# Issuing engine of the DMA transposes, order of evacuations, and place of the pool-map products in a fused streaming-encoder layer

### Which function is being tuned?

```python
D_MODEL, SEQ, D_FF, CHUNK, MEM_LEN = 1024, 4096, 2816, 64, 256
x = x + 0.5 * rms_norm(swiglu(rms_norm(x, ffn1_pre_g), ffn1_w_in, ffn1_w_out), ffn1_post_g)
h = rms_norm(x, mix_pre_g)
q, k, v, g_out, f_low, p_in, xq, gates = split(h @ w_in)
# A: gated linear attention, state carried over chunks of 64 frames
state = d_c[..., None] * state + einsum('bhck,bhcv->bhkv', k_c, v_c); o = einsum('bhck,bhkv->bhcv', q_c, state)
y_a = (rms_norm(o) * silu(g_out)) @ w_up_gla
# B: trailing means over 2/4/8/16 frames minus the frame, a 128x128 map per group, then a projection
y_b = (einsum('bsgc,gcd->bsgd', mixed, w_pool) * pool_scale) @ w_up_pool
# C: softmax attention of xq into 256 memory tokens, 4 heads
y_c = memory_cross_attention(xq, rms_norm(mem), w_mem_kv) @ w_up_xattn
gt = sigmoid(gates)
x = x + rms_norm((gt[0] * y_a + gt[1] * y_b + gt[2] * y_c) @ w_o, mix_post_g)
x = x + 0.5 * rms_norm(swiglu(rms_norm(x, ffn2_pre_g), ffn2_w_in, ffn2_w_out), ffn2_post_g)
y = rms_norm(x, final_g)
```

### What does the change do?

SP issues every DMA transpose (turn), in the middle of its sequence of weight stores and gain loads, and ACT's issues are taken out. The fold moves from the second half (h == 1) to the first half (h == 0) of its groups, for PE and ACT alike. In the mixer, PE projects value block (1, 1) ahead of scores(3) and reads memory block 3 only after the key transposes; ACT copies value (1, 1) ahead of exps(3), and copies the first two key blocks one at a time and ahead of attended(3). The uses at which weights are stored change too: the first two chunks of w1_in at the first use instead of the second, up_gla and its gates at the second instead of the fourth, the pool's gates at the third instead of the second.

```diff
--- before.py
+++ after.py
@@ -243,12 +243,10 @@
         def kept_at(slab):
             name, _, _, c0, _ = slab
             if name in ("w1_in", "w2_in"):
-                return 1 if c0 % DFF < (12 if name == "w1_in" else 4) * 128 else 0
-            if name == "up_gla" or name == "w_in" and 4112 <= c0 < 5136:
-                return 3
-            if name == "up_xattn" or name == "w_in" and c0 >= 6160:
+                return 1 if (2 if name == "w1_in" else 0) <= c0 % DFF // 128 < (12 if name == "w1_in" else 4) else 0
+            if name == "up_xattn" or name == "w_in" and c0 >= 5136:
                 return 2
-            if name == "w_in" and (c0 >= 5136 or c0 in (1536, 512, 2048, 2560)):
+            if name == "up_gla" or name == "w_in" and (c0 >= 4112 or c0 in (1536, 512, 2048, 2560)):
                 return 1
             return 0
 
@@ -341,6 +339,14 @@
                 s = n % NX
                 sp.wait_ge(dve_done, V["final", n // NB, n % NB])
                 sp.dma_start(out=y[n * 128:(n + 1) * 128, :], in_=xres[:, s, :]).then_inc(y_out[s], 16)
+
+            def turn(stage, u, blocks):
+
+                c0 = (u % 2) * U
+                for b in blocks:
+                    sp.wait_ge(dve_done, V["hb", stage, u, b])
+                    sp.dma_start_transpose(out=hT[:, :, c0 + b * 128:c0 + (b + 1) * 128], in_=hbuf[:, b, :]).then_inc(
+                        hT_in[u % 2][b], 16)
 
             stored = [0]
 
@@ -398,12 +404,29 @@
                 load_gain(gain_no(m, "pre_mix"))
                 load_gain(gain_no(m, "post_mix"))
                 first += ffn[0]
+                keep_weights(first)
+                if by_dma("mix", 2 * m):
+                    turn("mix", 2 * m, range(NB))
+                keep_weights(first + 3)
+                load_gain(gain_no(m, "pre2"))
+                turn("mix", 2 * m + 1, (0, 1))
+                keep_weights(first + 4)
+                turn("mix", 2 * m + 1, (2,))
+                keep_weights(first + 5)
+                turn("mix", 2 * m + 1, (3,))
                 keep_weights(first + 12)
-                load_gain(gain_no(m, "pre2"))
                 load_gain(gain_no(m, "post2"))
+                keep_weights(first + 25)
+                turn("ffn2", 2 * m, (0, 1))
+                keep_weights(first + 26)
+                turn("ffn2", 2 * m, (2,))
+                keep_weights(first + 27)
+                turn("ffn2", 2 * m, (3,))
                 first += 44
                 keep_weights(first + 4)
                 load_gain(gain_no(m, "final"))
+                if by_dma("ffn2", 2 * m + 1):
+                    turn("ffn2", 2 * m + 1, range(NB))
                 if m + 1 < ntiles:
                     load_gain(gain_no(m, "pre1_next"))
                 first += ffn[1]
@@ -610,7 +633,7 @@
                             keys(6)
                         else:
                             values(6)
-                    if kv and h == 1 and g in (4, 5) and jj in (2, 3):
+                    if kv and h == 0 and g in (4, 5) and jj in (2, 3):
                         slab[0] = ib + 1
                         fold(g - 4, 2 * jj - 4, 6)
                 slab[0] = no[len(no) - 1][1] + 1
@@ -829,11 +852,11 @@
                 pe.wait_ge(*slot_fill(iv))
                 after("v", u, 0, 0)
                 project_t(2, wv, 0, "v", 0, 1)
+                after("v", u, 2, 0)
+                project_t(4, wv, 1, "v", 1, 1)
                 after("v", u, 1, 0)
                 after("av", u, 0)
                 scores(3, 1, 0)
-                after("v", u, 2, 0)
-                project_t(4, wv, 1, "v", 1, 1)
                 read_memory(1, 6)
                 after("Pe", u, 2)
                 after("v", u, 3, 0)
@@ -856,7 +879,6 @@
                 project(2, wk, 2, "k", 2)
                 project(0, wk, 3, "k", 3)
                 P["slab used", ik] = P.n
-                read_memory(3, 3)
 
 
                 wg, ig = [None], [None]
@@ -868,7 +890,7 @@
                     if c == 0:
                         pe.wait_ge(dve_done, V["kT", u, 0])
                     elif c == 1:
-                        after("kt", u)
+                        after("kt", u, 1)
                     else:
                         after("sg", u, c - 2)
                     project(4 + c % 2, wg[0], c % 4, "g", c)
@@ -905,7 +927,8 @@
                 after("av", u, 2)
                 keys_t(0, 5)
                 keys_t(1, 7)
-                after("kt", u)
+                read_memory(3, 3)
+                after("kt", u, 0)
                 update(0)
                 for c in range(7):
                     if c == 0:
@@ -998,13 +1021,6 @@
                 act.activation(out=dst[:, :, c0 + b * 128:c0 + (b + 1) * 128],
                                in_=psum16(bank).rearrange("p (c t) -> p c t", c=8), func=AF.Copy).then_inc(
                     act_done, A.tick("hT", stage, u, b))
-
-            def transpose_in(stage, u, b):
-
-                c0 = (u % 2) * U
-                act.wait_ge(dve_done, V["hb", stage, u, b])
-                act.dma_start_transpose(out=hT[:, :, c0 + b * 128:c0 + (b + 1) * 128], in_=hbuf[:, b, :]).then_inc(
-                    hT_in[u % 2][b], 16)
 
             def dumped():
 
@@ -1105,7 +1121,7 @@
                                 act.activation(out=Vt[:, blk, :], in_=psb[6 + blk][:], func=AF.Copy).then_inc(
                                     act_done, A.tick("Vt"))
                         jj = j - groups(f)[g][0]
-                        if h == 1 and g in (4, 5) and jj in (2, 3):
+                        if h == 0 and g in (4, 5) and jj in (2, 3):
                             at = [n for n, slab in enumerate(plan) if slab == ("up_pool", 0, 4, (g - 4) * 512, 512)][0]
                             for gg in (2 * jj - 4, 2 * jj - 3):
                                 act.wait_ge(pe_done, P["fold", g - 4, gg])
@@ -1124,9 +1140,7 @@
                         if i == 4:
                             rstd_x("final", u1 - 2, 0, 4, 1)
                     for b in trailing(kv, f, i):
-                        if by_dma(st, u1):
-                            transpose_in(st, u1, b)
-                        else:
+                        if not by_dma(st, u1):
                             evac_hT(st, u1, b, (base + 6 + b % 2) % 8, hT, U)
 
             def ffn_out(m, f):
@@ -1156,9 +1170,7 @@
                         square_out(st, u1, 0, b)
                     if more:
                         for b in (b0, b0 + 1):
-                            if by_dma(nxt, un):
-                                transpose_in(nxt, un, b)
-                            else:
+                            if not by_dma(nxt, un):
                                 evac_hT(nxt, un, b, out_bank(st, 1, b), hT, 0)
                 if f == 2 and more:
                     for b in range(NB):
@@ -1198,9 +1210,6 @@
                     act.activation(out=la[:, b, :], in_=la[:, b, :], func=AF.Ln, bias=1.0).then_inc(
                         act_done, A.tick("sp", u, b))
 
-                def next_hT(b):
-                    transpose_in(nx, un, b)
-
                 def exps(b, b0, b1):
                     act.wait_ge(dve_done, V["nmax", u, b])
                     if b:
@@ -1262,38 +1271,35 @@
                 pooled(0, 0)
                 pooled(1, 5)
                 pooled(2, 3)
-                next_hT(0)
                 exps(1, 6, 7)
                 pooled(3, 4)
                 probs(0, 1)
                 value(0, 0, 2)
                 value(1, 0, 0)
-                next_hT(1)
                 exps(2, 5, 3)
                 value(2, 0, 4)
                 attended(0, 1)
                 value(3, 0, 7)
                 probs(1, 6)
                 value(0, 1, 2)
-                next_hT(2)
+                value(1, 1, 4)
                 exps(3, 1, 0)
-                value(1, 1, 4)
                 attended(1, 6)
                 value(2, 1, 7)
                 probs(2, 5)
                 value(3, 1, 2)
                 decays()
                 mult(0)
-                next_hT(3)
                 attended(2, 5)
                 mult(1)
                 probs(3, 3)
                 mult(2)
                 mult(3)
+                act.wait_ge(pe_done, P["kt", u, 0])
+                for b in range(2):
+                    act.activation(out=kt[:, b, :], in_=psum16((4 + 5) % 8)[:, b * 512:(b + 1) * 512], func=AF.Copy).then_inc(
+                        act_done, A.tick("kt", u, b))
                 attended(3, 3)
-                act.wait_ge(pe_done, P["kt", u, 0])
-                act.activation(out=kt[:, 0:2, :].rearrange("p b d -> p (b d)"), in_=psum16((4 + 5) % 8), func=AF.Copy).then_inc(
-                    act_done, A.tick("kt", u))
 
                 def state_copy(c):
 
```

### What does the profiler show before the change?

One profiled execution on the slowest core, in us unless ns is written; L12 is line 12 of the kernel. 1 busy time (PEld: TensorE's weight loads), 2 busy tenths in 40 slices (PEclk: granted clock), 3 DMA queues, 4 the chain that ended last, 5 costly groups with the idle time before them and its releaser, 6 DMA issues.

```text
span 3246.9 us, 46188 instructions; the slowest of 8 cores (3216.4 to 3246.9 us)
## 1 busy us (share of the span) xinstructions
PE 3129.0 (96%) x15656; PEld 1457.3 (45%) x15656; DVE 1366.6 (42%) x1926; ACT 1187.2 (37%) x2371; POOL 465.3 (14%) x537
## 2 busy tenths in 40 slices
PE   6989999999899999999999999999999999999998
PEld 2434444444444444444444444444444444444443
DVE  2214657421421475741152166664133227575313
ACT  4214636321421363631241155553134126373313
POOL 1011414100000040400000022210000003030000
PEclk8999999999999999999999999999999999999999
DMA  9899999977982567583253354444145154434323
GB/s 172 148 174 222 138 203 156 175 165 140 230 218 83 173 142 183 135 201 87 104 162 143 127 156 128 152 124 149 69 157 175 57 176 131 156 117 157 96 85 136
DMA packets 228948, 479.18 MB, mean 148 GB/s; under 512 B 69616, under 2 KB 173680, under 8 KB 196464
## 3 DMA queue, kind: packets, MB, share of 16 engines
q0 software_dynamic: 138448, 355.52, 45.1%
q1 hardware_dynamic: 31136, 106.03, 9.8%
q10 hardware_dynamic: 59136, 14.69, 3.0%
HBM read 480.42 MB, written 72.35 MB: 170 GB/s over the span
## 4 chain that ended last, share of the span: by engine, by line
PE 85%; DMA 7%; ACT 4%; issue 2%; DVE 2%; ACTq 0%; DVEq 0%; SPq 0%; POOL 0%; POOLq 0%
PE ps L496 84%; DMA wring<-ffn_w_out 2%; DMA wring<-ffn_w_in 1%; ACT state L1306 1%; DMA wring<-w_up_gla 1%; DMA wring<-wscr 1%; ACT uT L1209 1%; DMA xres<-x 1%; DMA y<-xres 1%; ACT hbuf L1350 1%; PE ps L509 0%; DMA wscr<-wring 0%; DVE state L1643 0%; DVE uT L1570 0%; ACT state L1024 0%
## 5 line engine op out<-in xcount | busy, mean ns | idle before, releaser
L496 PE MATMUL ps<-hT,wring 128*128 128x512 bf16 x8704 | 1949.1, 380 | 25.3 <-ACT uT L1189 10.6
L496 PEld LDWEIGHTS ps<-hT,wring 128*128 128x128 bf16 x8704 | 846.4, 98 | 1045.3 <-issue 55.6
L496 PE MATMUL ps<-wring,uT 128*128 128x512 bf16 x3328 | 725.3, 380 | 14.4 <-DMA wring<-ffn_w_out 12.8
L1477 DVE TENSOR_TENSOR uT<-satmp,ps 128x512 bf16<-128x512 f32 x352 | 241.5, 687 | 916.0 <-PE ps L496 866.7
L1063 ACT ACTIVATE satmp<-ps 128x512 f32<-128x512 f32 x352 | 209.5, 597 | 867.9 <-PE ps L496 864.1
L496 PEld LDWEIGHTS ps<-wring,uT 128*128 128x128 bf16 x3328 | 325.5, 98 | 408.0 <-issue 19.8
L478 POOL DMA_DIRECT2D wring<-wscr x282 | 157.7, 559 | 1978.2 <-PE ps L496 1854.8
L1392 DVE TENSOR_TENSOR ybuf<-ps,gbuf 128x512 f32<-128x512 f32 x192 | 132.4, 691 | 412.3 <-ACT state L1017 409.2
L1017 ACT ACTIVATE state<-ps 128x512 bf16<-128x512 f32 x192 | 114.7, 597 | 483.1 <-PE ps L496 472.9
L496 PE MATMUL ps<-uT,wring 128*128 128x512 bf16 x1024 | 253.6, 380 | 6.9 <-DMA wring<-w_up_gla 6.8
L1337 ACT ACTIVATE satmp<-ps 128x512 f32<-128x512 f32 x192 | 113.8, 597 | 375.7 <-DVE uT L1676 137.8
(11 more groups left out here) (119 smaller groups left out, 1692.3 us busy)
## 6 DMA issues: line engine op xcount, KB each, us to landing
wring<-wscr POOLq DMA_DIRECT2D x208, 1024.0 KB, 6.1
wscr<-wring SPq DMA_DIRECT2D x44, 1024.0 KB, 10.1
wring<-w_in POOLq DMA_DIRECT2D x30, 1024.0 KB, 15.9
wring<-ffn_w_in POOLq DMA_DIRECT2D x24, 1024.0 KB, 17.7
wring<-wscr POOLq DMA_DIRECT2D x46, 512.0 KB, 5.9
wring<-wscr POOLq DMA_DIRECT2D x28, 768.0 KB, 5.1
xres<-x SPq DMA_DIRECT2D x32, 512.0 KB, 9.5
y<-xres SPq DMA_DIRECT2D x32, 512.0 KB, 6.7
```

What stands on the lines that cost most here:

```text
L496: return pe.matmul(out, lhsT=lhsT, rhs=rhs, start=start, stop=stop)
L1477: dve.tensor_tensor(out=uT[:, j, h * U:(h + 1) * U], in0=satmp[:, i % 2, :], in1=psb[(base + 2 * (i % 3) + 1) % 8][:], op=ALU.mult).then_i ...
```

### What were the times without the change?

| quantity | value |
| --- | --- |
| time, median of 3 runs | 3250.36 us |
| time of the profiled execution | 3248.44 us |
| its span on the slowest core (core 6) | 3246.9 us |
| PE busy / DVE busy / ACT busy | 3129.0 / 1366.6 / 1187.2 us |
| granted TensorE clock, mean of core 6 | 0.990 |
| PE busy in 200 to 260 us, granted clock, DMA share | 48.33 us, 0.91, 1.10 |
| PE busy in 460 to 520 us, granted clock, DMA share | 54.41 us, 0.94, 1.08 |
| DMA transposes on ACT's queue | 56, median 1318 ns of issue, 8723 ns the longest |
| SP waiting for the fold's copies before it stores up_pool | 39.7 us in 2 waits |

### Did it help?

Change in run time: -0.29%.

The kernel took 3242.78 us, median of 12 runs, beside 3250.42 us for the kernel before; the ratio is 0.9971, with a 95% interval of 0.9958 to 0.9984. That is a gain of 0.3%, 8 us by the medians and 9 us by the ratio, where 22 us were forecast. The profiled execution took 3239.5 us, with a span of 3238.0 us on its slowest core (core 1). A later run on another chip gave 0.9993 (0.9976 to 1.0010), so the gain may be smaller still. Some executions on all eight cores are disturbed on one die; the ratios leave them out, and all rows and figures by core are of undisturbed dies.

The account below looks back on a forecast made before the run. TensorE, busy 3129.0 of 3246.9 us, was taken as the bound. Terms 8 + 11 + 6 + 3 - 4 = 24 us, less a little for later waits, gave 3228 us, range 3208 to 3247.

Parts of the forecast that it names:

- the sum for the mixers: Eight mixers: 8 us from moving the transposes' issue to SyncE, 11 us from reordering ScalarE's copies.
- the hold of ScalarE in the first tile: First tile's two mixers: a transpose issue holds ScalarE 5.35 us; issuing on SyncE wins about 4 us each, 8 us.
- the reordered copies: All eight mixers: earlier value block (1, 1) copy and nearly filled key-copy wait win about 1.4 us each, 11 us.
- what later waits take back: Whole kernel: later waits reclaim part of the 24 us sum, put only as "a little".
- the 0.8 us of the key copy: Mixers: TensorE's 0.8 us wait for the key copy is nearly filled by the moved memory read.
- The earlier fold: Before the first mixer: SyncE stores up_pool and later slabs sooner, winning 6 of 12.8 us of w_out waits.
- up_gla from the scratch: Second tile: reading up_gla from the scratch removes one of two waits of 3.4 us, counted as 3 us.
- The cost of the added stores: First tile's second mixer (two more slabs) and the opening (one slab's worth), where DMA is full: 4 us charged.
- The way to a slower kernel: First two tiles: transposes queue behind SyncE's 1 MB stores, hold hbuf's squares; added stores stall the weight ring: about 3262 us.

### Why the direction was right and the size was not

**The main cause.** A mixer's front is here the stretch from ScalarE's copy of the forget projection (the flow copy) to VectorE's last state updates. The change made the front faster on TensorE, ScalarE and VectorE and left GpSimd where it was (its last pool map ended 57.3 us after the flow copy before and 57.7 us after in the first mixer, 54.8 us both times in the second), so a wait of ScalarE on GpSimd's last pool map, which had cost nothing, became the one that ended last. In three of the eight mixers the first silu copy of the out-gate waits for that map (6.2 us in the first, 3.0 in the second, 3.3 in the seventh), the first state copy stands behind it in ScalarE's program, and TensorE waits for the state copies: 1.9 us in the kernel before, 19.2 us after. With nothing else changed than that wait, split so that each silu copy waits only for the pool group that it overwrites, the changed kernel ran at 0.9933 of the time of the kernel before in place of 0.9971 (measured apart, but the intervals, 0.9915 to 0.9951 and 0.9958 to 0.9984, do not overlap), and TensorE's wait fell to 7.3 us. The same split in the kernel before gave 0.9992, no gain: there ScalarE reached the silu copy after the map was done. In the seventh mixer the wait has a second condition: GpSimd started 1.5 us late there, and in a run of the changed kernel in which it started on time (the one with the storing uses of the kernel before) this mixer had no such wait.

**The step that failed** is the sum for the mixers, 8 us for the hold of ScalarE in the first tile and 11 us for the reordered copies, with only about 2 us of the whole forecast set aside for what later waits take back. It followed TensorE and ScalarE and took for granted that what they win reaches the end of the front; GpSimd's chain, which runs beside them for 30 us, was not in the sum. The eight fronts took 588.2 us before, 588.9 us after, and 570.1 us with the split wait. So 18.1 us were there to be won, and all of them were lost to one wait.

That 18.1 us is close to the 19 of the sum, and that 0.9933 of 3250 us is the 22 us that were forecast, is in part luck: the hold gave more than its term and the copies less (below), about 2 us come from the late start in the seventh mixer, which the forecast did not have (70.3 us there, against 72.2 us where GpSimd started on time), and the fold gave nothing that the time shows.

**The hold of ScalarE by the transposes' issue** was forecast at 8 us and measured, with the pool's wait split, at 10.4 us: with the issue back on ScalarE the first two fronts took 74.5 and 75.6 us in place of 69.7 and 70.0. In the other six the place of the issue made no difference above 0.3 us, as forecast. The mechanism was right, the term a little small.

**The reordered copies** were forecast at 1.4 us in each of eight mixers, 11 us; with the wait split the fronts leave 7.7 us for them (18.1 less 10.4), the late start in the seventh mixer included. In the five mixers that never waited for the last pool map (the third to sixth and the eighth) they gave 0.5 us a mixer, with the wait split or not. The wait of 1.77 us for the value block is gone, but TensorE then waits 1.93 us for the probabilities' copy, at a place where the kernel before lists no wait, since the exponentials before it start only when VectorE has the maxima. That the next wait is this one the forecast had seen. It had also counted the 0.8 us of the key copy, and that only moved: the wait for the key copy is gone, but TensorE's wait on the state copies rose from 0.2 to 0.9 us in each of these mixers. The key copies now start 52.3 us after the flow copy in place of 53.2, the first state copy at 55.6 us in place of 56.0; between the two stand the last attended copy, a table load of 1.28 us and the silu copy. Added up, TensorE's waits for these copies of ScalarE in the third mixer went from 3.9 us (1.8 + 1.1 + 0.8 + 0.2) to 3.5 us (1.9 + 0.9 + 0.7).

The third mixer of the kernel after shows the new wait:

```profile
1154.67 0.47 ACT L1218 ACTIVATE uT<-ps,nmax 128x256 f32<-128x256 f32 x1 [3.64 <-DVE nmax L1559]
...
1157.44 1.05 ACT L1226 ACTIVATE uT<-ps 128x1024 bf16<-128x1024 bf16 x1
...
1158.63 0.61 PE L519 MATMUL ps<-uT,Vt 128*128 128x128 bf16 x8 [1.93 <-ACT uT L1226]
```

**The earlier fold** of the pool maps into up_pool, forecast at 6 us off the waits for w_out, showed no gain in the time: with it put back the kernel ran at 0.9987 of the time of the kernel before, against 0.9993 for the changed kernel on the same chip. The waits for w_out did fall, from 14.4 to 8.0 us in the mean of eight cores, but the earlier product wants its slab earlier, and TensorE waits 2.5 us for that (4.0 us on the slowest core). Where the rest was lost stays open.

**up_gla from the scratch**, forecast at 3 us, is about right: with the weights stored at the uses of the kernel before, the two stretches of the second tile around it took 3.6 us more. The cost of the added stores, put at 4 us, is about right too: they fall into the first tile's second mixer, TensorE waits 4.5 us for up_gla there (0.1 us with the old uses), and the stretch behind that mixer took 5.4 us more. In these stretches the new storing uses gave nothing on balance; by the measured times the old ones were 0.11% slower, within noise.

**The way to a slower kernel** that was named had two parts. Transposes that queue behind stores on SyncE and stall the squares did not come: TensorE waited 1.2 us for those squares in the whole run, and 1.0 us before. Added stores that stall the weight ring came, as the 4.5 us for up_gla.

### What carries over to other kernels?

Before adding up what faster copies win, list every engine whose result is wanted at the end of the stretch, and read from the timeline when each has it ready; the slack of the next one bounds the gain. Here GpSimd's was 2.6 us in the first mixer of the slowest core (1.6 us in the mean of eight cores), against 5.4 us expected there (4 from the hold, 1.4 from the copies). A wait for the last of several parts, put on the first of several users of one buffer, is worth splitting part by part: here it cost nothing until the engine that waits became faster.

### What did the runs show of the hardware that was not expected?

**GpSimd and VectorE set each other's pace, and the start decides which one.** In the seventh mixer GpSimd's chain began 1.5 us late (25.0 us after the flow copy, not 23.5), at 2700.80 us, behind VectorE's norm. From the timeline of the kernel after:

```profile
2699.58 1.28 DVE L1387 SCALAR_TENSOR_TENSOR hbuf<-xres,rsx,gbuf 128x1024 bf16<-128x1024 f32 x1
...
2700.80 1.08 POOL L463 TENSOR_TENSOR ybuf<-ybuf 128x527 f32<-128x527 f32 x1
...
2702.04 1.49 POOL L468 TENSOR_SCALAR ybuf<-ybuf 128x512 f32<-128x512 f32 x1 [0.17 <-POOL ybuf L463]
...
2703.65 1.21 DVE L1576 TENSOR_TENSOR_SCAN uT<-mask,uT 128x512 f32<-128x512 bf16 x1
2703.68 2.25 POOL L471 TENSOR_TENSOR uT<-ybuf 128x512 bf16<-128x512 f32 x1
```

and from that of the kernel before, third mixer, where the two started together:

```profile
1140.06 2.19 DVE L1381 SCALAR_TENSOR_TENSOR hbuf<-xres,rsx,gbuf 128x1024 bf16<-128x1024 f32 x1
1140.09 1.07 POOL L440 TENSOR_TENSOR ybuf<-ybuf 128x527 f32<-128x527 f32 x1
...
1141.33 2.27 POOL L445 TENSOR_SCALAR ybuf<-ybuf 128x512 f32<-128x512 f32 x1 [0.17 <-POOL ybuf L440]
...
1143.75 1.28 POOL L448 TENSOR_TENSOR uT<-ybuf 128x512 bf16<-128x512 f32 x1
1143.82 2.29 DVE L1570 TENSOR_TENSOR_SCAN uT<-mask,uT 128x512 f32<-128x512 bf16 x1
```

The norm took 1.28 us alone and 2.19 us beside GpSimd, the scan 1.21 us when it began just ahead of GpSimd's subtraction and 2.29 us just behind it; the subtraction took 2.25 and 1.28 us. With the late start VectorE was done sooner (its fourth maximum at 36.8 us after the flow copy, not 38.4) and GpSimd later (the last map at 55.5 us, not 53.2). This front took 75.8 us with the wait on the last map and 70.3 us with the wait split, where the five mixers that started on time and never waited took 72.0 us either way. The Trainium skill, page "SBUF — State Buffer", section "Who interferes with whom", says that a VectorE instruction with two SBUF inputs contends with a GpSimd instruction that reads SBUF, and that the issue order decides which one waits; the rows of the scan agree. The norm's do not show that order: in the third mixer it is listed 0.03 us ahead of GpSimd's addition, and yet it was the one that took longer. What made the chain start late in the seventh mixer stays open; with the weights stored at the uses of the kernel before it started at 23.5 us.

**A DMA transpose can hold the queue that issues it for many times its usual 1.2 us.** The issue on SyncE, in the kernel after (min, median, max in ns):

```profile
L348 SPq DMA_TRANSPOSE hT<-hbuf x56: 1216/1224/9426, 323.7 to 3019.8; - x56
```

The long holds did not go away with the move; on SyncE none of TensorE's waits is on a transpose.

**An idle TensorE costs more than the idle time.** In the first mixer its waits on state copies fell by 6.0 us with the split wait (6.9 to 0.9 us), but the front by 8.4 us; in the second they fell by 2.9 us and the front by 5.1, in the seventh by 3.1 and 5.5. Around the wait of 6.65 us, which ended at 363.62 us, the granted clock was 0.50 (1.2 GHz) from 360 to 370 us, and 0.91 in the mean of 340 to 400 us; with the split wait and no such gap it was 1.00, 2.4 GHz throughout:

```profile
360.00:370.00 10.00, 6.23 (x32) 3.00 (x32) 4.29 (x10) 5.56 (x9) 3.25 (x6) 0.50 0.76 119
340.00:400.00 60.00, 52.30 (x325) 25.75 (x324) 36.09 (x70) 38.03 (x71) 24.57 (x26) 0.91 0.80 135
```

```profile
340.00:400.00 60.00, 57.67 (x355) 28.63 (x360) 44.12 (x82) 39.78 (x73) 24.73 (x27) 1.00 0.98 160
```

The first fence is the kernel after, the second the one with the split wait; the columns are the stretch and its length in us, busy us of PE, PE's weight loads, DVE, ACT and POOL, then the granted clock, the DMA share and GB/s. In the second and seventh mixer, over 40 us from 45 us after the flow copy, the clock was 0.91 in the kernel after and 1.00 with the split wait. That the lower clock makes up the whole difference is not shown.
